# Decoder block on eight cores: weights of the single block split inside their f32 words, norm gain folded into the shared weights, and a new order of the steps

### What is the reference?

```python
def reference(x, mem, ...):
    n = _rms_norm(h, norm_mix[l])
    z = n @ w_in[l]                               # 1024 x 5632
    q_r, k_r, v_r, g_r, u_s5, q_m, gates = jnp.split(z, offsets, axis=-1)
    ret = _retention(_rope(q_r), _rope(k_r) * (RET_DK ** -0.5), v_r)   # state from all blocks before
    ssm = _s5(u_s5, ...)                          # complex scan over the sequence
    k_m, v_m = jnp.split(_rms_norm(mem, norm_mem[l]) @ w_mem_kv[l], 2, axis=-1)
    mattn = _memory_attention(q_m, k_m, v_m)
    merged = (gate_r * (ret @ w_branch_ret[l]) + gate_s * (ssm @ w_branch_s5[l])
              + gate_m * (mattn @ w_branch_mem[l]))
    h = h + merged @ w_out[l]
    h = h + _peer(_rms_norm(h, norm_ffn[l]), peer_w_q[l], peer_keys[l], peer_u[l], peer_v[l])
    return _rms_norm(h, norm_final)

def _peer(...):   # 8 heads, top 16 of 128 x 128 product keys, for each token 128 gathered expert rows
    ug = jnp.take(u_exp, ib, axis=0); vg = jnp.take(v_exp, ib, axis=0)
    act = jax.nn.gelu(jnp.einsum("td,thkd->thk", xb, ug)) * wb
    return jnp.einsum("thk,thkd->td", act, vg)
```

### Which lines change?

The units used by all blocks (`k`, `v`, `uq`, `mem`) are still staged and split, now with the norm gain as a factor, so the tokens of the blocks before are split as they are; all their low parts are VectorE's. The twelve units used by one block alone (`q`, `g`, gates, branches, output) are loaded in f32 straight into their place in four pieces of two row tiles. There the upper 16 bits of each word are the high part as they stand, and VectorE writes the low part over the lower 16 bits. TensorE then reads either part with a step of two bf16 elements. The tokens of the blocks before and the memory tokens are treated in the same way. Only the own block is multiplied by the gain and split as before. The first two blocks go in pairs: each row tile of `k`, then of `v`, then of `u`, serves both blocks before the next. Each engine has a list of steps of its own, and four gate projections move in among the blocks. The row factor of `k` goes into the eviction of `v` on ScalarE; the rope's sums move from GpSimd to VectorE; the memory norm is taken from rows on ScalarE in place of TensorE sums. The weights' row tiles lie partition first in HBM.

The core of the diff:

```diff
-UNITS = ["uq", "k", "v", "mem", "q", "g"] + [("gate", i) for i in range(6)] + [("br", 0), ("br", 1), ("out", 0), ("out", 1)] \
-    + [("wq", i) for i in range(4)]
+SHARED = ["k", "v", "uq", "mem"]
+STREAMED = [("gate", 0), ("gate", 1), ("gate", 2), ("gate", 3), "q", "g", ("gate", 4), ("gate", 5), ("br", 0), ("br", 1), ("out", 0), ("out", 1)]
+UNITS = SHARED + STREAMED + [("wq", i) for i in range(4)]
 UNIT = {u: n for n, u in enumerate(UNITS)}
-SLOT = [0, 1, 2, 3, 4, 3, 0, 1, 4, 2, 3, 0, 1, 4, 2, 3, 0, 1, 4, 2]
-NSLOT = 5
+SLOT = [0, 1, 2, 3, 3, 5, 4, 3, 5, 4, 3, 5, 0, 1, 2, 4, 3, 5, 0, 1]
+NSLOT = 6
+PIECES = 4
+ROWS = KD // PIECES
...
+    ks, vs, us, ms = (split(unit) for unit in SHARED)
+    sp = [("tokens", 0), *ks[:2], ("tokens", 1), *ks[2:], ("rows", 0), *vs[:4], ("rows", 1), *vs[4:], ("rest",), *us[:4], ("own",), *us[4:], ("tokens", 2),
+          ("rows", OWN), ("memload",), ("rows", 2), ("tokens", 3), *ms, ("rows", 3), ("tokens", 4), ("rows", 4),
...
+    act = [*ks, ("rows", 0), *vs, ("rope", 0), ("rows", 1), *us, ("own",), ("rows", OWN), ("v", 0), ("v", 1), ("u", 0), ("u", 1), ("rows", 2), ("memsq",), ("rope", 1),
...
+    dve = [("x", 0), ("x", 1), *ks, ("rope", 0), *vs[:5], ("k", 0), ("k", 1), *vs[5:], *us, ("own",), ("x", 2), ("own_low",), ("rope", 1), ("s5", 0), ("memlo",),
...
+           ("k", 5), *low(("gate", 1)), ("x", 6), *low(("gate", 2)), ("k", 6), ("x", OWN), ("cs", OWN), *low(("gate", 3)),
+           ("gm", 0), ("gm", 1), ("uturn",), ("gm", 2), ("gm", 3), ("k", OWN), ("gm", 4), ("gm", 5), ("gm", 6), ("gm", 7), ("carry",), *low("q"), ("scan", 0), ("scan", 1), *low("g"), ("q", OWN),
+           *low(("gate", 4)), ("g", OWN), ("score",), ("ascore", 0), ("ascore", 1), ("mix",), *low(("gate", 5)), ("retained",),
...
+    pe = [("pair", "k"), ("pair", "v"), ("pair", "u"), ("k", 2), ("state", 0), ("state", 1), ("v", 2), ("u", 2), ("bturn",), ("state", 2), ("k", 3), ("memrow",), ("mk",), ("mv",), ("v", 3), ("u", 3), ("state", 3),
+          ("lturn", 0), ("lturn", 1), ("k", 4), ("lturn", 2), ("lturn", 3), ("v", 4), ("u", 4), ("state", 4), ("gate", 0), ("k", 5), ("v", 5), ("state", 5), ("gate", 1), ("u", 5),
+          ("k", 6), ("gate", 2), ("v", 6), ("u", 6), ("state", 6), ("u", OWN), ("gm", 0), ("gm", 1), ("uturn",), ("gm", 2), ("gm", 3), ("k", OWN), ("gm", 4), ("gm", 5), ("gate", 3), ("gm", 6), ("gm", 7), ("v", OWN),
...
-def split_on_pool(s):
-    _, unit, i = s
-    share = POOL_SHARE[UNITS[unit]]
-    return (i + 1) * share // KD > i * share // KD
...
+    def halves_of(tensor):
+
+        return tensor[:, :, :].bitcast(BF16).rearrange("p k (t c) -> p k t c", c=2)
+
+
+    w = [at("w", 16384 * i, f"w{i}", [P, KD, 2, HALF], BF16) for i in range(4)]
+    wf = [at("w", 16384 * i, f"wf{i}", [P, KD, HALF]) for i in range(NSLOT)]
+    wq = [wf[SLOT[UNIT[("wq", i)]]] for i in range(4)]
+    wh = [halves_of(wf[i]) for i in range(NSLOT)]
...
             elif k == "load":
+                unit = UNITS[s[1]]
+                before = [m for m in range(s[1]) if SLOT[m] == SLOT[s[1]]]
+                if before:
+                    by_pe(sp, LAST_USE[UNITS[before[-1]]])
+                if unit == ("gate", 1):
+                    by_pe(sp, LAST_USE["mem"])
+                    sp.wait_ge(memrs_ready, 1)
+                elif unit == ("gate", 2):
+                    sp.wait_ge(m_ready, 1)
+                    by_pe(sp, ("lturn", 3))
+                for i in range(PIECES):
+                    rows = slice(ROWS * i, ROWS * (i + 1))
+                    sp.dma_start(wf[SLOT[s[1]]][:, rows, :], ins["weights"][s[1], :, rows, :]).then_inc(landed(unit, i)[0], 16)
...
                 b = s[1]
-                part = nh[2 if b == OWN else b % 2]
-                if b >= 2:
-                    pool.wait_ge(xf_in[b % 2], 16 * (b // 2 + 1))
-                    pool.tensor_tensor(xf[b % 2][:, :, :], xf[b % 2][:, :, :],
-                                       col("g_mix").unsqueeze(2).to_broadcast([P, KD, P]), ALU.mult).then_inc(xg_pool, 1)
-                    pool.wait_ge(xh_done, b + 1)
-                    pool.tensor_tensor(part[:, :, 1, :], xf[b % 2][:, :, :], part[:, :, 0, :], ALU.subtract).then_inc(xl_pool, 1)
-            elif k == "rows":
...
+                    link(pool.tensor_tensor(decayed[:, b, :], col("kfac")[:, RH * b:RH * b + RH], rs(b).to_broadcast([P, RH]), ALU.mult))
+                    pool.tensor_tensor(decayed[:, b, :], decayed[:, b, :], rs(b).to_broadcast([P, RH]), ALU.mult).then_inc(rs_done, 1)
...
-            elif k == "split" and SPLIT_OUT[s][0]:
-                src, hi, lo = split_views(s)
-                pool.wait_ge(split_hi, SPLIT_NO[s] + 1)
-                pool.tensor_tensor(lo, src, hi, ALU.subtract).then_inc(lo_pool, 1)
...
-                act.activation(hi, src, ACT.Copy).then_inc(split_hi, 1)
+                act.activation(hi, src, ACT.Copy, scale=gain_of(s[1], s[2])).then_inc(split_hi, 1)
...
+                    for hd in range(RH):
+                        cols = slice(RD * hd, RD * hd + RD)
+                        i = act.activation(v[b % 2][:, cols], bank(s)[:, cols], ACT.Copy, scale=decayed[:, b, hd:hd + 1])
+                    i.then_inc(main_out["act"], 1)
...
+            if k == "pair":
+                unit = "uq" if s[1] == "u" else s[1]
+                cols = SW if s[1] == "u" else HALF
+                banks = [free((s[1], b))[:, 0:cols] for b in range(2)]
+                for kd in range(KD):
+                    rows_ready(pe, unit, kd)
+                    for b in range(2):
+                        if s[1] == "k" and kd == 0:
+                            pe.wait_ge(x_split, b + 1)
+                        mm = three(banks[b], lambda i: halves(b)(kd, i), lambda i: weight(unit, kd, i, slice(0, cols)), kd == 0, kd == KD - 1)
+                        if kd == KD - 1:
+                            mm.then_inc(main_full, 1)
...
+            if k == "x":
                 b = s[1]
-                dve.wait_ge(xf_in[b], 16)
-                tt(xf[b][:, :, :], xf[b][:, :, :], col("g_mix").unsqueeze(2).to_broadcast([P, KD, P]), ALU.mult).then_inc(xg_dve, 1)
-            elif k == "x" and s[1] < 2:
-                b = s[1]
-                dve.wait_ge(xh_done, b + 1)
-                tt(nh[b][:, :, 1, :], xf[b][:, :, :], nh[b][:, :, 0, :], ALU.subtract).then_inc(xl_dve, 1)
-            elif k == "split" and not SPLIT_OUT[s][0]:
+                dve.wait_ge(xf_in[b % NX], 16 * (b // NX + 1))
+                tt(xh[b % NX][:, :, :, 0], xf[b % NX][:, :, :], xh[b % NX][:, :, :, 1], ALU.subtract).then_inc(x_split, 1)
+            elif k == "own":
+                dve.wait_ge(own_in, 16)
+                tt(own_f[:, :, :], own_f[:, :, :], col("g_mix").unsqueeze(2).to_broadcast([P, KD, P]), ALU.mult).then_inc(own_gained, 1)
+            elif k == "own_low":
+                dve.wait_ge(own_hi, 1)
+                tt(own_hl[:, :, 1, :], own_f[:, :, :], own_hl[:, :, 0, :], ALU.subtract).then_inc(own_ready, 1)
+            elif k == "split":
                 src, hi, lo = split_views(s)
                 dve.wait_ge(split_hi, SPLIT_NO[s] + 1)
-                tt(lo, src, hi, ALU.subtract).then_inc(lo_dve, 1)
+                stt(lo, src, gain_of(s[1], s[2]), hi, ALU.mult, ALU.subtract).then_inc(low_ready, 1)
+            elif k == "low":
+                unit, rows = UNITS[s[1]], slice(ROWS * s[2], ROWS * (s[2] + 1))
+                dve.wait_ge(*landed(unit, s[2]))
+                halves = wh[SLOT[s[1]]]
+                tt(halves[:, rows, :, 0], wf[SLOT[s[1]]][:, rows, :], halves[:, rows, :, 1], ALU.subtract).then_inc(low_ready, 1)
...
+                c, sn = half_heads(rot[0][:, :]), half_heads(rot[1][:, :])
+                tt(dst[:, :, 0, :], c[:, :, 0, :], sn[:, :, 1, :], ALU.subtract)
+                tt(dst[:, :, 1, :], sn[:, :, 0, :], c[:, :, 1, :], ALU.add).then_inc(done, 1)
...
```

More of the change, by code:

```diff
@@ L115 @@
 GROUPS = [(n, 4) for n in range(0, SLOTS - 12, 4)] + [(n, 2) for n in range(SLOTS - 12, SLOTS - 4, 2)] + [(n, 1) for n in range(SLOTS - 4, SLOTS)]
-def make_steps():
[L119 to L159, removed]
@@ L189, in __init__, with taken @@
         self.no, self.bank, self.reader, self.out, self.before = {}, {}, {}, {}, {}
-        count, last = {"act": 0, "dve": 0}, {}
-        for s in STEPS:
+        last = {}
+        for s in STEPS["pe"]:
             for part in self.parts(s, readers):
-                e = readers[s[0]] if s[0] in readers else "dve"
-                count[e] += 1
                 b = bank_of(len(self.no), part)
-                self.no[part], self.bank[part], self.reader[part], self.out[part] = len(self.no), b, e, count[e]
+                self.no[part], self.bank[part], self.reader[part] = len(self.no), b, readers.get(part[0], "dve")
                 self.before[part] = last.get(b)
                 last[b] = part
+        for e in ("act", "dve"):
+            n = 0
+            for s in STEPS[e]:
+                for part in self.taken(s):
```

(180 more changed lines are left out.)

246 lines of the change are left out of this document (115 added, 131 removed).

### Where does the old version spend its time?

How to read it: one execution, slowest core, us unless ns; L and a number is a source line. 1 busy time by engine, 2 the same in 40 slices (tenths; PEclk the granted TensorE clock), 3 DMA queues, 4 the chain that set the end, 5 groups by cost and what they waited for, 6 DMA issues and landing times.

```text
span 708.1 us, 6718 instructions; the slowest of 8 cores (700.8 to 708.2 us)
## 1 busy us (share of the span) xinstructions
PE 539.9 (76%) x2050; PEld 284.2 (40%) x2050; DVE 473.8 (67%) x1157; ACT 215.8 (30%) x449; POOL 304.0 (43%) x268
## 2 busy tenths in 40 slices
PE   2997979999949989887695854874775776757774
PEld 0555547655526545884242321331332332323321
DVE  4856798888997775635948549358467476386443
ACT  4745317445518253123212112021112121021112
POOL 2871846766755942322252432432532432433300
PEclk9997989999969799999898898887987987898999
DMA  8970700846583599999999999999999999999992
GB/s 242 319 275 25 212 27 17 260 121 169 163 232 119 143 270 310 319 331 341 324 342 343 341 342 326 339 349 335 341 331 335 346 343 338 328 341 342 342 343 89
DMA packets 44946, 190.33 MB, mean 269 GB/s; under 512 B 4720, under 2 KB 4976, under 8 KB 28272
## 3 DMA queue, kind: packets, MB, share of 16 engines
q0 software_dynamic: 18432, 134.23, 55.4%
q1 hardware_dynamic: 25904, 54.95, 25.3%
q10 hardware_dynamic: 576, 0.74, 0.6%
HBM read 189.38 MB, written 0.52 MB: 268 GB/s over the span
## 4 chain that ended last, share of the span: by engine, by line
PE 28%; DVE 26%; DMA 26%; issue 9%; POOL 5%; ACT 4%; SPq 1%; POOLq 0%; DVEq 0%; ACTq 0%
DMA rows<-in_experts,idx 24%; PE main L881 9%; DVE w L1152 6%; PE main L1065 4%; PE main L848 4%; PE main L849 4%; PE main L850 4%; DVE junk L1520 3%; ACT w L702 1%; DMA more_stage<-in_weights 1%; DVE match L1507 1%; DVE match L1506 1%; DVE chosen L1508 1%; PE misc L956 1%; DMA late_stage<-in_weights 1%
## 5 line engine op out<-in xcount | busy, mean ns | idle before, releaser
L881 PE MATMUL main<-rows,diag 128*128 128x512 f32 x512 | 261.9, 672 | 115.5 <-ACT diag L660 115.4
L632 POOL DMA_INDIRECT rows<-in_experts,idx x128 | 137.4, 1074 | 251.4 <-PE main L881 193.6
L1520 DVE CUSTOM_DVE_ANT_0 junk<-rows,x_expert 128x1024 f32<-128x1024 f32 x128 | 154.0, 1224 | 124.9 <-DMA rows<-in_experts,idx 124.5
L881 PEld LDWEIGHTS main<-rows,diag 128*128 128x128 f32 x512 | 108.7, 217 | 268.0 <-ACT diag L660 138.8
L848 PE MATMUL main<-w,x_split 128*128 128x512 bf16 (+1 forms) x256 | 95.3, 372 | 15.6 <-DVE w L1152 13.2
L849 PE MATMUL main<-w,x_split 128*128 128x512 bf16 (+1 forms) x256 | 95.2, 372 | 0.0
L850 PE MATMUL main<-w,x_split 128*128 128x512 bf16 (+1 forms) x256 | 95.0, 371 | 0.0
L822 ACT ACTIVATE gel<-hid 128x4 f32<-128x4 f32 (+2 forms) x37 | 7.6, 205 | 246.6 <-DVE hid L1520 246.6
L1152 DVE TENSOR_TENSOR w<-stage,w 128x512 bf16<-128x512 f32 x36 | 36.9, 1050 | 15.6 <-ACT w L702 15.1
L567 POOL TENSOR_TENSOR w<-stage,w 128x512 bf16<-128x512 f32 x26 | 35.7, 1384 | 25.9 <-ACT w L702 25.9
L660 ACT ACTIVATE diag<-con,fac 128x128 f32<-128x128 f32 x128 | 41.4, 390 | 8.5 <-DVE fac L1117 8.5
(11 more groups left out here) (330 smaller groups left out, 678.3 us busy)
## 6 DMA issues: line engine op xcount, KB each, us to landing
stage<-in_weights SPq DMA_DIRECT2D x62, 256.0 KB, 5.8
late_stage<-in_weights SPq DMA_DIRECT2D x54, 256.0 KB, 4.3
wq<-in_weights SPq DMA_DIRECT2D x4, 2048.0 KB, 23.1
x_turned<-in_x_turned SPq DMA_DIRECT2D x8, 512.0 KB, 6.4
x_rows<-in_x_rows SPq DMA_DIRECT2D x8, 512.0 KB, 9.2
more_stage<-in_weights SPq DMA_DIRECT2D x12, 256.0 KB, 9.9
rows<-in_experts,idx POOLq DMA_INDIRECT x128, 21.8
mem_t<-in_mem_turned SPq DMA_DIRECT2D x1, 1024.0 KB, 16.3
```

The costliest lines, as they stand in the source:

```text
L632: pool.indirect_dma_start(buf[n % NBUF][:, :], None, ins["experts"], bass.IndirectOffsetOnAxis(idx[:, n:n + 1], 0)).then_inc(got[n % NBUF] ...
L881: mm = pe.matmul(sum_ps[j][:, :], diag[:, n % 8, :], buf[n % NBUF][:, D + j * HALF:D + (j + 1) * HALF], start=n == 0, stop=n == SLOTS - 1)
L1520: dve.tensor_tensor_reduce(junk[:, n % 2, :], buf[n % NBUF][:, 0:D], xe[:, :], 1.0, 0.0, ALU.mult, ALU.add, hid[:, n:n + 1]).then_inc(dott ...
```

### How fast was the old version?

| | us |
|---|---|
| median of 3 runs (709.35 to 717.79) | 717.4 |
| the profiled execution, own time | 710.33 |
| its span, slowest core | 708.1 |
| TensorE busy (76%) | 539.9 |
| VectorE busy (67%) | 473.8 |
| GpSimd busy (43%) | 304.0 |
| ScalarE busy (30%) | 215.8 |
| gathers (`q0`), share of 16 DMA engines' span | 55.4% |

### Faster or slower?

The edit cost 4.8% of the run time.

The changed kernel takes 745.75 us (median of 10 runs, 744.35 to 764.31) against 709.89 us for the kernel before beside it: ratio 1.0481, 95% interval [1.0439, 1.0522]. It is slower by about 36 us. Each kernel has a few executions that are some 18 us longer, at a lower granted clock on some cores; the ratio leaves them out. The 709.89 us are the median of ten runs, among them the three whose median of 717.4 us stands above.

The account below looks back on a forecast made before the run. TensorE was taken to bound the kernel before 282 us, DMA gathers from 322 us; gains of about 5 (start), 10 (last stretch) and 2 or 3 us (memory norm) made about 18 us, giving 700 us, between 683 and 717.

Parts of the forecast that it names:

- The stage of the gathers: From 322 us to the end: gathers fill the DMA queues (share 0.96, 327 GB/s); the change leaves this stage as it is.
- TensorE bounds the stage before it: Before 282 us: TensorE busy 238 of 268.5 us; only some 31 us of waits and the start can be won.
- The waits of the last stretch: Last stretch before the gathers: TensorE's waits are mostly on low parts; 10 of 18 us expected to go.
- Loads no longer wait for staging: Last stretch before the gathers: loads freed from staging, one of the reasons given for the 10 us gain.
- Four gates move forward: Last stretch before the gathers: four gates done earlier, one of the reasons given for the 10 us gain.
- Pairs give about 5 us at the start: Start, eight low parts on VectorE in 11.5 us: two blocks of TensorE work per arriving row tile, about 5 us gained.
- The memory norm: Memory norm: its sums are taken away from TensorE, for a gain of 2 or 3 us.
- VectorE hardly gets more work: VectorE takes GpSimd's low parts, at 1.22 us per 1,024 columns: about 78 us against 73 in the two groups shown.
- The strongest way to the other side: Slower step-of-two reads on TensorE, or low parts over 2 us (some 45 us more VectorE): about 728 us; slower: chance 0.09.
- A denser TensorE may be granted a lower clock: TensorE before the gathers: with fewer waits its granted clock may be lower (0.89 to 0.93 in these stretches).

### Why was the prediction wrong?

The prediction was 700 us, between 683 and 717; the kernel takes 745.75 us. The step that failed is the one that took 18 us out of 31 us of TensorE's waits and assumed that the new lists add none: after the change these waits were 65.3 us. The base was off too: 700 is 18 us below 717.4, the median of three runs, and the median of ten is 709.89.

The main cause is the order of the steps, by which loads, evictions and low parts that others need stand behind steps that wait. With the same instructions on the same engines and only their order in the lists changed, the kernel took 708.11 us, 37.6 us less than the changed kernel and 0.26% less than the kernel before. Of that, 11.6 us came from SyncE's list of loads alone (734.17 us), another 11.5 us from one eviction on ScalarE and the low parts of `q` and `g` on VectorE (722.69 us), and 14.6 us from further moves on VectorE and TensorE.

The expected gain did not come even then. In the reordered kernel TensorE was idle for 31.4 us before the query stage, against 30.7 in the kernel before. The kernel before with one edit, all its low parts on VectorE, took 701.43 us (ratio 0.9877), which is less than the 708.11 us (0.9974) of the whole change reordered. So the other parts (words split in place, pairs, memory norm, the moved rope sums and gates) together gave nothing beside that; which of them costs time was not tested.

Point by point:

- *The stage of the gathers is untouched and ends earlier or later only as it begins.* Right but for 2.7 us. It kept its DMA share of 0.96; the first gather went from 290.2 to 329.8 us, and the span from 708.2 to 745.1 us, so from that gather to the end it takes 415.3 us instead of 418.0.
- *TensorE bounds the stage before it, with some 31 us of waits, and the change removes 18 of them.* This is the step that failed. The 31 us were read rightly (30.7), but they were taken as waits that could only shrink. After the change the idle time of TensorE was 65.3 us (13.5 to 322 us). I had priced the work of each engine and read the new lists for what moves forward, but not for what each step now stands behind.
- *The waits of the last stretch are mostly on low parts, and 10 of its 18 us go.* The reading holds for a part at most. None of these waits of the kernel before, from 186 to 282 us, ends with a low part of weights:

```profile
PE misc L993 <- DVE s_t L1360: 7.8, 1, 7.8
PE misc L866 <- DVE merged L1432: 3.1, 2, 2.2
PE misc L993 <- DVE prod L1336: 2.2, 1, 2.2
```

  `s_t` and `prod` are the retention scores and the S5 products; VectorE made low parts for 15.6 us between 188 and 205 us, right before and between them, which ties these 10 us to low parts, but not the rest. After the change TensorE waited for low parts directly, 16.3 us from 186 to 322 us.
- *Loads no longer wait for staging.* They waited for something else. The weights of gate 2 take the place of VectorE's scratch tables, and SyncE works its list off in order. So from 102.4 to 138.3 us it issued nothing, with the token rows of block 5 behind that load. TensorE's wait of 13.4 us for `v` came at the end of this, with 6.2 us of a held-up GpSimd operation in the same chain, and went when these rows were loaded first.
- *Four gates move forward, so the last stretch has fewer waits for low parts.* The gates did move, but the low parts of `q` stood between other steps on VectorE, and TensorE waited 12.1 us for them at one point, while VectorE had waited 11.3 us for TensorE just before the same part. After these low parts were put into that hole, the 12.1 us wait was gone.
- *Pairs give about 5 us at the start.* In part: TensorE was busy for 3.3 us more before 60 us (42.2 against 38.9), and for 2.0 us more in the reordered kernel. Its wait for the first low parts, 14.5 us against 13.3, stayed.
- *The memory norm gives 2 or 3 us.* The wait that it was to remove did go; it was this one in the kernel before:

```profile
PE misc L907 <- ACT mem_sq L709: 4.0, 1, 4.0
```

  But TensorE then waited 5.1 and 3.7 us for tables of the S5 part, which it had not done before, so no gain shows.
- *VectorE hardly gets more work.* Right. It is busy for 465.0 us against 473.8. Its low parts of weights took 84.7 us where 78 had been reckoned: 62.5 against 58.6 for the 48 of 1,024 columns, 22.2 against 19.2 for the 32 of 512. The kernel before took 701.43 us when all its low parts were given to VectorE alone, 1.2% less. That part of the change is a gain by itself; in the last units, on top of the better order, sharing with GpSimd again gave 5.4 us.
- *The strongest way to the other side: reads with a step of two, or low parts that stay at over 2 us.* Neither came at such a size: low parts took 1.40 us, and reads cost a little. A row of TensorE's timeline stands for each matmul; both kinds here are at the full granted clock (1.00 from 208 to 218 us):

```profile
213.59 0.39 PE L858 MATMUL main<-wf,own_hl 128*128 128x512 bf16 x1
213.81 0.39 PE L859 MATMUL main<-wf,own_hl 128*128 128x512 bf16 x1
...
215.55 0.38 PE L857 MATMUL main<-w,x_turned 128*128 128x512 bf16 x1
215.77 0.38 PE L858 MATMUL main<-w,x_turned 128*128 128x512 bf16 x1
```

  From 208.62 to 213.81 us the 24 matmuls on weights with a step of two start 226 ns apart, those on packed weights 216 ns: 10 ns each, by estimate some 3 us for the 288 of the twelve units. With tokens of a step of two as the stationary operand (the second kind), nothing is lost.
- *A denser TensorE may be granted a lower clock.* In the middle stretch it was the reverse: with TensorE busy for 91 of 126 us the granted clock was 0.84, and with 118 of 126, in the reordered kernel, it was 0.97. But from 186 to 282 us the same two kernels had 0.88 and 0.82, with TensorE busy for 78 us in both, so busy time alone does not tell the clock. After the 13.4 us wait the first matmuls of 512 columns started 0.43 us apart (163.57 to 165.71 us), which is the 1.2 GHz level, and then 0.23. So this wait cost more than its own length; that and the 3 us above are in the 5.4 us by which TensorE's busy time grew before the expert stage, how much each was not measured. The Trainium skill ("TensorE: Matmul & The Clock Gate", "Wait — 56ns, not 53.3ns?") gives 426.7 ns between starts at 512 columns at the low level and 215.7 ns at the high one; the trace agrees, with 0.43 and 0.216 us, the latter for packed weights.

The range was too narrow for a change that rewrites five lists at once: it held the size of the expected gain, and nothing for a new wait. It gave a chance of 0.09 to a slower kernel.

### What carries over to other kernels?

When a change rewrites the order, read each engine's new list, and the DMA queue's above all, for the waits that a step inherits from those ahead of it: here a load that waited for a table held up the small loads behind it, and SyncE issued nothing for 35.9 us. Price a change of order by walking one block through all the queues, not by the sum of busy times: here VectorE's moved by under 2%, as reckoned, and the kernel's time by 5%, the other way than forecast. Test the parts of a change one by one: here one of them alone gave 1.2%, and all together, even reordered, 0.3%. Put work that has slack (low parts, prefetches) where its engine waits, and what another engine waits for ahead of it.

### What did the runs show of the hardware?

A GpSimd operation on a single column, the root of the norm, took 6.19 us where the next one took 0.54 us:

```profile
153.67 6.19 POOL L588 TENSOR_TENSOR stat<-stat 128x1 f32<-128x1 f32 x1
...
162.98 0.54 POOL L588 TENSOR_TENSOR stat<-stat 128x1 f32<-128x1 f32 x1
```

```profile
153.45 1.36 DVE L1160 TENSOR_TENSOR x_turned<-x_turned 128x1024 bf16<-128x1024 f32 x1 [3.33 <-DMA x_turned<-in_x_turned]
154.64 4.86 DVE L1175 TENSOR_TENSOR wf<-wf 128x1024 bf16<-128x1024 f32 x4
```

It ended at 159.86 us, 0.36 us after five VectorE instructions in a row, each with two inputs in SBUF. With the loads alone reordered, another operation on one column (the norm's step before the root), 0.19 us in the changed kernel, took 5.70 us, and ended at 153.75 us, when five such VectorE instructions ended at 153.74. The Trainium skill ("SBUF — State Buffer", "Who interferes with whom") says that the port pair which VectorE and GpSimd share is an exclusive lock, and that a VectorE instruction with two SBUF inputs contends with a GpSimd one that reads SBUF. The trace agrees, and shows a small operation held through the whole run of instructions in these two cases, in the first of them on the path of the norm. The Trainium skill ("SBUF — State Buffer", "Door 1: The DMA port swizzle") lets bf16 be read with a step of up to 8 elements at no cost. Measured at a step of two, a matmul of 512 columns lost 10 ns (226 ns between starts against 216) when the weights were the moving operand, and here the measurement decides.
